# Eight more early key pages go through DRAM scratch: 40 staged pages, 20 gathered in the search loop and 20 behind it

**Trace summary.** One profiled execution on the slowest core, in us unless ns is written; L12 is line 12 of the kernel. 1 busy time (PEld: TensorE's weight loads), 2 busy tenths in 40 slices (PEclk: granted clock), 3 DMA queues, 4 the chain that ended last, 5 costly groups with the idle time before them and its releaser, 6 DMA issues.

```text
span 1659.8 us, 29654 instructions
## 1 busy us (share of the span) xinstructions
PE 1624.9 (98%) x11324; PEld 1397.9 (84%) x11324; DVE 854.4 (51%) x2059; ACT 685.9 (41%) x1448; POOL 583.0 (35%) x715
## 2 busy tenths in 40 slices
PE   8999999999999999999999999999999999999997
PEld 6653464599977777776999999999999999999997
DVE  5486889998655566765545223232323123232424
ACT  4574887588346665553522112122221112222223
POOL 1100334457567777772234041232305022231300
PEclk9999999999999999999999999999999999999999
DMA  8211302225589877779101010201111020111102
GB/s 251 64 51 55 116 23 81 61 82 174 184 280 330 296 243 225 253 212 276 58 1 52 34 69 1 73 29 51 51 51 51 0 101 0 51 51 51 64 3 106
DMA packets 88619, 174.34 MB, mean 105 GB/s; under 512 B 10619, under 2 KB 38639, under 8 KB 88258
## 3 DMA queue, kind: packets, MB, share of 16 engines
q1 hardware_dynamic: 67138, 101.17, 18.4%
q0 software_dynamic: 21376, 71.75, 13.9%
HBM read 152.01 MB, written 20.88 MB: 104 GB/s over the span
## 4 chain that ended last, share of the span: by engine, by line
PE 83%; DVE 7%; issue 6%; DMA 2%; ACT 1%; SPq 0%; POOL 0%; DVEq 0%; ACTq 0%
PE psum L2046 8%; PE psum L2044 8%; PE psum L2033 8%; PE psum L2034 8%; PE psum L2032 8%; PE psum L2045 8%; PE psum L1707 3%; PE psum L1549 2%; PE psum L1827 2%; PE psum L1550 2%; PE psum L1551 2%; PE psum L1849 2%; PE psum L1506 2%; PE psum L1867 2%; PE psum L1973 2%
## 5 line engine op out<-in xcount | busy, mean ns | idle before, releaser
L1373 ACT ACTIVATE hrelu<-psum 128x384 f32<-128x384 f32 (+1 forms) x96 | 45.4, 472 | 503.4 <-PE psum L2034 503.4
L2032 PE MATMUL psum<-n_hi,wup_hi 128*128 128x384 f32 (+1 forms) x768 | 251.1, 327 | 0.0
L2044 PE MATMUL psum<-h_hi,wdn_hi 128*128 128x384 f32 (+1 forms) x768 | 251.0, 327 | 0.0
L2034 PE MATMUL psum<-n_hi,wup_lo 128*128 128x384 f32 (+1 forms) x768 | 250.9, 327 | 0.0
L2033 PE MATMUL psum<-n_lo,wup_hi 128*128 128x384 f32 (+1 forms) x768 | 250.9, 327 | 0.0
L2046 PE MATMUL psum<-h_hi,wdn_lo 128*128 128x384 f32 (+1 forms) x768 | 250.3, 326 | 0.0
L2045 PE MATMUL psum<-h_lo,wdn_hi 128*128 128x384 f32 (+1 forms) x768 | 250.1, 326 | 0.0
L2699 DVE TENSOR_TENSOR h_lo<-h_full,h_hi 128x384 fp32r<-128x384 f32 (+1 forms) x96 | 112.9, 1189 | 260.5 <-ACT h_hi L1381 251.8
L2704 DVE TENSOR_TENSOR x_region<-psum,x_region 128x384 f32<-128x384 f32 (+1 forms) x192 | 102.8, 536 | 252.9 <-PE psum L2046 251.8
L1044 POOL TENSOR_TENSOR wup_lo<-wup_full,wup_hi 128x4096 fp32r<-128x4096 f32 x8 | 72.5, 9064 | 386.8 <-ACT wup_hi L1349 386.8
L1220 ACT ACTIVATE arena<-x_region,arena 128x384 bf16<-128x384 f32 (+2 forms) x192 | 166.4, 871 | 6.1 <-POOL arena L969 6.1
(11 more groups left out here) (349 smaller groups left out, 3115.9 us busy)
## 6 DMA issues: line engine op xcount, KB each, us to landing
wup_full<-in_w_up SPq DMA_DIRECT2D x8, 2048.0 KB, 7.8
wdn_full<-in_w_down SPq DMA_DIRECT2D x8, 2048.0 KB, 7.8
arena<-k_scratch SPq DMA_DIRECT2D x32, 256.0 KB, 5.1
arena<-in_x_prompt SPq DMA_DIRECT2D x14, 512.0 KB, 11.1
arena<-in_w_in SPq DMA_DIRECT2D x3, 2048.0 KB
arena<-in_w_in SPq DMA_DIRECT2D x12, 512.0 KB, 5.6
k_scratch<-arena SPq DMA_DIRECT2D x24, 256.0 KB, 2.5
out<-arena SPq DMA_DIRECT2D x17, 256.0 KB, 4.6
```

What stands on the lines that cost most here:

```text
L2032: pe.matmul(b, wu_hi[:, k, col], n_hi[:, k, o:o + w], start=(k == 0), stop=False)
L2034: i = pe.matmul(b, wu_lo[:, k, col], n_hi[:, k, o:o + w], start=False, stop=(k == KT - 1))
L2044: pe.matmul(b, wd_hi[:, f, col], h_hi[:, hf, 0:w], start=(f == 0), stop=False)
```

**Old kernel.**

| | before |
|---|---|
| median of 3 runs | 1660.2 us |
| profiled execution, its time | 1661.54 us |
| its span in the profile | 1659.8 us |
| PE busy | 1624.9 us, 98% |
| POOL busy | 583.0 us, 35% |
| DVE busy | 854.4 us, 51% |
| ACT busy | 685.9 us, 41% |
| share of the chain that ended last: PE | 83% |

**Reference program.**

```python
def sample_attention(q, k_new, v_new, qi, ki_new, wi, cache_k, cache_v, cache_kidx,
                     page_table, rel_bias):
    ...
    idx = select_keys(indexer_scores(qi, wi, ki_all), q_pos, n_sel)
    ...
    return sparse_attend(q, gather(cache_k, k_new), gather(cache_v, v_new), q_pos, idx, rel_bias)

def reference(...):
    q, k, v, qi, ki, wi, bg, cg, h = project(rmsnorm(xp, g_mix[l]), w_in[l])
    a = prompt_attention(q, k, v, qi, ki, wi, rel_bias)
    b, conv_p = conv_mixer(bg, cg, h, zeros, conv_w[l])
    xp = out_and_mlp(xp, a, b, w_out[l], g_mlp[l], w_up[l], w_down[l])
    ...
```

**Change tried.** Sequence 0 joins the staged pages, so 40 pages are staged in place of 32, and 8 fewer are gathered directly. `FROM_FIRST_LISTS` goes from 16 to 24; as only 20 steps of the search remain from step 44 on, 20 gathers are made in the loop and 20 behind it. On SP, the wait for all stores moves from ahead of sequence 1 to ahead of sequence 0's first read, which stands ahead of the near page of sequence 0 and of the loads of the bias, values and queries.

```diff
-STAGED = [(b, t, 0) for b in (1, 2, 3, 4) for t in range(8)]
-FROM_FIRST_LISTS = 16
+STAGED = [(b, t, 0) for b in (0, 1, 2, 3, 4) for t in range(8)]
+FROM_FIRST_LISTS = 24
...
             sp.wait_ge(pj_ready, UPOS[("h", (3, 2))] + 1)
+            def staged_rows(b, t):
+
+                r = k_order(b, t)
+                for kk in range(2):
+                    if (b, t, kk) in STAGE_NO:
+                        n = STAGE_NO[b, t, kk]
+                        sp.wait_ge(k_used, r + 1)
+                        sp.dma_start(kring[:, r % 4, kk, :], kscr[n * P:(n + 1) * P, :]).then_inc(kring_back[r % 4], 16)
+
+            for i in range(4):
+                sp.wait_ge(bounce_out[i], bounce_emptied(i, len(STAGED)))
+            staged_rows(0, 0)
             near_page(0, 1, ck, kring, near_in[0], k_used)
+            staged_rows(0, 1)
+            staged_rows(0, 2)
             sp.wait_ge(pj_ready, len(UNITS))
...
-            def staged_rows(b, t):
...
+            for t in range(3, NPAGE_TILES):
+                staged_rows(0, t)
             for b in range(1, DB):
-                if (b, 0, 0) in STAGE_NO:
-                    for i in range(4):
-                        sp.wait_ge(bounce_out[i], bounce_emptied(i, len(STAGED)))
                 staged_rows(b, 0)
                 near_page(b, 9 * b + 1, ck, kring, near_in[0], k_used)
```

**Predicted.** The prediction took PE, busy for 98% of the span, as the bound of attention and MLP. It summed 1660.2 + 9.5 us to about 1669.7 us and predicted 1669.5 us, range 1665 to 1674 us.

**Outcome.** Slower: a run takes 0.82% more time than it did.

| | before | after |
|---|---|---|
| median | 1661.71 us (8 runs, 1660.07 to 1663.94) | 1674.97 us (7 runs, 1672.85 to 1678.68) |
| profiled execution, its time | 1661.54 us | 1673.54 us |
| its span in the profile | 1659.8 us | 1671.8 us |
| PE busy | 1624.9 us | 1624.4 us |

The change makes the kernel slower: ratio 1.0082, 95% interval 1.007 to 1.0093, which is 13.3 us by the medians (1674.97 - 1661.71). The prediction had the direction right and the size too small: it gave 1669.5 us with a range up to 1674 us. Of the 5.5 us between forecast and measurement, 1.5 us is the starting point (1660.2 us from three runs, 1661.71 us from eight); the rest is the size of the loss. PE does the same work; the added time is idle.

A forecast was written before the change was run, and what follows sets the result against it.

The forecast's parts named there:

- The eight direct gathers that go away bring nothing by themselves.: Direct gathers on POOL: dropping eight gains nothing, as PE is busy 98% of the span and POOL 35%, off the path.
- The lateness of the last staged gather: On POOL behind the search loop: the last staged gather is issued at about 467.3 us in place of 458.03 us.
- The cadence: Staged gathers behind the loop: 1.89 us each, from a 7.1 us round trip of four bounce buffers.
- The tail behind it: After the last staged gather: gather 3.8, store 3.3, read back 3.3 us; sequence 0's first page there at 478 to 480 us.
- the start slips by 8 to 10 us: PE's start on the sampled keys slips 8 to 10 us; near page lands at about 480 to 481 us.
- What comes on top: Bias and value loads slip, and tile 3's read waits for the sample values' landing: may add 1 to 3 us.
- Nothing behind it is idle enough to give that back.: After the start of the sampled keys: the slip is not recovered, since PE is the bound of attention and MLP.
- The way to the other side that the prediction named: End of projection: faster stores, start slip within PE's near-page wait, smoother ring; about 1659.5 us; chance of within 0.2%: 0.05.

**Why the prediction was right in kind and too small in size.**

**The main cause.** The loss is the length of the chain of staged gathers (pages that POOL fetches early and that are parked in DRAM scratch), which now ends after the input projection instead of before it. POOL has four bounce buffers for them, so each staged gather waits until the store four gathers before it has landed. With 40 pages, 20 of them behind the search loop, the last gather was issued at 468.74 us (458.03 us before), and PE, done with the projection, stood idle for 13.4 us until that gather had landed (4.49 us), was stored (2.88 us) and the first page of sequence 0 was read back (5.32 us). Its first key tile came 12.04 us later. With four pages fewer PE's wait in that place was 5.6 us and the time 7.9 us above before; with eight fewer that wait was gone, and the 4.6 us by which that kernel was still slower arose in later sequences. The two profiled executions differ by 12.0 us, the medians by 13.3 us.

**"The eight direct gathers that go away bring nothing by themselves."** Right: PE's markers show no stretch that got faster from sequence 1 on; the slip goes from 13.23 us at sequence 1 to 13.32 us at sequence 7. The forecast gave as its reason that POOL is 35% busy and off the path. That average hides a stage. When sequence 4 was gathered directly again (32 pages, sequences 0 to 3), PE waited 3.0 us for value gathers in sequences 4 and 5 and the markers slipped by 3.8 us there; POOL waited for PE for only 0.9 us of 83 us. In this kernel, staging pays in sequence 4, where key and value gathers share a full POOL, and bought nothing in sequence 0.

**The lateness of the last staged gather: 467.3 us predicted, 468.74 us measured.** The first gather behind the loop came 1.50 us later (predicted 2 for the four gathers in the loop); in the kernels with 32 and 36 pages, which have the same loop, it came at 429.31 and 428.65 us against 428.73 us before, so this cost is not clear of the differences between executions. The cadence was mis-sized: the prediction divided the whole stretch by 16 gathers and had 1.89 us each; from first to last issue it is 15 steps, 1.95 us before (458.03 - 428.73 = 29.30), and it became 2.03 us after (38.51 us in 19 steps). That is 1.4 us in all.

**The tail behind it.** Predicted: 3.8 us for the gather, 3.3 us for the store and 3.3 us for the read back, from medians, plus some queue time, so that the page is there at 478 to 480 us; measured 4.49 + 2.88 + 5.32 us with 0.3 us in between, and PE started at 481.72 us. The read back is the term that failed most: 5.32 us against 3.3 us. The 3.3 us was the median over stores and reads mixed. The page of the profile of the kernel before has them apart (how many, size, median us to landing), the reads first:

```profile
arena<-k_scratch SPq DMA_DIRECT2D x32, 256.0 KB, 5.1
k_scratch<-arena SPq DMA_DIRECT2D x24, 256.0 KB, 2.5
```

The second line covers 24 of the 32 stores. So a read took 5.1 us already before the change, and the measured 5.32 us is near that median. Single reads vary: the same read took 3.71 us in the kernel with 36 pages. Its stretch was full (DMA busy share 0.98 from 478 to 482 us), but no run separates that from what a read costs by itself. With the late last gather (1.4 us) and this read (2.0 us) the step "the start slips by 8 to 10 us" came out at 11.31 us for the near page, the moment it named, and 12.04 us for the first key tile in front of it. The Trainium skill, page "DMA: Bandwidth & Descriptors", section "Rules for kernel authors", says that a DMA that reads what an earlier one wrote has to wait for the earlier one's completion semaphore; this case's chain agrees, as store and read stand one after the other in it, 2.88 and then 5.32 us.

**What comes on top.** The prediction gave 1 to 3 us for the later bias and value loads and for tile 3's read behind the wait for the sample values, and then summed to 9.5 us, which its own terms (8 to 10, and 1 to 3) did not bear out: 11 us was their middle. This slip in the sum is the second step that failed, and it is worth 1.5 us. The term itself was right: between the near pages of sequences 0 and 1 another 1.92 us were lost (the slip grows from 11.31 to 13.23 us). 0.77 us of it is an idle gap before tile 3 (it started at 494.29 us): SP stood for 7.3 us until the sample values had landed, and issued tile 3's read only at 488.97 us. The granted clock was 0.50 from 474 to 490 us, which is 1.2 GHz, after PE had done nothing since 468.3 us; the near page's transposes took 1.09 us there and 0.63 us before, the key transposes two tiles on 1.78 us and 1.27 us before, 0.97 us together. The prediction did not have the clock at all. The Trainium skill, page "TensorE: Matmul & The Clock Gate", section "What's actually happening", says that the throttled state is the default and activity releases it; the rows agree, with 0.86 and 0.50 in the idle stretches and 1.00 again from 490 us.

**"Nothing behind it is idle enough to give that back."** Right in the main: the slip was 13.32 us at sequence 7, 12.64 us at the output projection, 12.0 us at the end.

**The way to the other side that the prediction named: the stores land faster, the start hardly slips, about 1659.5 us.** It did not happen. The last store took 2.88 us in place of 3.3 us, but the gather ahead of it took 4.49 us and the read behind it 5.32 us, and the start slipped by 12.04 us.

**The strongest rival for the cause, that the wait or the scratch read for sequence 0 costs by itself.** Refuted. With the wait for all stores moved and nothing else, the kernel took 1660.98 us against 1661.15 us. With 32 pages that include sequence 0, read through scratch with 20 gathers in the loop, the first key tile came at 468.39 us without a wait for scratch. And with 40 pages but sequence 0's reads issued ahead of the last stores, the time stayed at 1674.93 us: PE then waited for the direct gathers that follow the staged ones (tile 0 at 477.65 us), and after that for the last store, which holds memory that DVE has to clear; and tile 3's read, behind value loads that also follow the last store, came too late by 1.73 us. Four paths hang on the last staged gather (the read back, the direct gathers, the release of the memory, the loads on SP's queue), and shortening one leaves the others.

**What stays open.** With 36 pages the median is 7.9 us up. The trace shows 6.4 us lost between the projection's end and sequence 1, but its projection ended 2.4 us earlier than before, and its execution was the fastest of the four (1664.87 us, 3.3 us above the profiled one before). What makes the executions of that kernel differ by 6 us was not tried. The other traces of added kernels also come from the fastest execution of each, so they show where time is lost and not all of what the medians lose.

**What to carry to other kernels.**

Work that is moved ahead of a stage through few buffers is a serial chain with its own rate; write down when it ends, and compare that with when its stage begins. Here, with 20 gathers in the loop, 32 pages were done in time and PE did not wait; with 36 it waited 5.6 us and with 40 13.4 us, so between 36 and 40 each page cost 1.95 us of waiting. Take a duration from transfers of its own kind: the median over stores and reads hid that a read took twice as long as a store (5.1 against 2.5 us). Then add the clock that PE loses while it waits.

**What the runs showed that was not expected.**

With four more transfers of 256 KB (three reads and the near page) issued just ahead of it, the last staged gather took 7.17 us to land in place of 4.49 us, in one execution each; that these transfers are the cause was not tested. And PE ran its first 8 us behind the 13.4 us gap at a granted clock of 0.50, while before, behind gaps of 0.53, 1.61 and 0.78 us, the clock was 0.60 over 474 to 478 us and 1.00 after.
